# Selection-score statistics of both head groups in one VectorE pass, in a hybrid sparse-attention decoder layer

## The chip, the cores and the metric

The kernel runs on all 8 cores of one Trainium2 chip. The metric is the device time of the slowest core, in microseconds (us). The cores work alone: four batch entries, two cores to each, and a core owns 16 of the 32 query tiles (128 rows each) of its batch entry, the even or the odd ones. Both cores of a pair compute all keys and values for themselves.

A core has these engines: TensorE (PE in the profile) for matrix products, ScalarE (ACT) for exponentials and copies out of the accumulators, VectorE (DVE) for everything elementwise, GpSimd (POOL), and SyncE (SP), which issues the transfers. Each works through its own list of instructions in order and waits on semaphores for the others.

## What is computed

One normalised input feeds two attention groups, A (native sparse attention, here NSA) and B (an indexer picks 256 keys per query, here DSA), both with 8 heads in 2 key/value groups. The changed lines compute which 16 key blocks of 64 keys a query of group A may look at, from the probabilities of its attention over compressed blocks:

```python
def compressed_branch(q, kc, vc):
    ...
    s = jnp.einsum('bsgrd,bcgd->bgrsc', q, kc) * ATTN_SCALE
    p = masked_softmax(s, cmp_end[None, :] <= t[:, None])
    o = jnp.einsum('bgrsc,bcgd->bsgrd', p.astype(vc.dtype), vc)
    return o, p

def selection_indices(p_cmp):
    ...
    imp = jnp.einsum('bgrsc,cj->bgsj', p_cmp, overlap)
    t = jnp.arange(S)
    cur = t // SEL_BLOCK
    forced = (j[None, :] == 0) | (j[None, :] == cur[:, None]) | (j[None, :] == cur[:, None] - 1)
    imp = jnp.where(forced, FORCE, imp)
    imp = jnp.where(j_start[None, :] <= t[:, None], imp, NEG)
    _, idx = lax.top_k(imp, min(SEL_TOPN, n_sel))
    return idx.transpose(0, 2, 1, 3)

def dsa_branch(q, k, v, qi, ki, wi):
    ...
        logits = jnp.einsum('bthd,bsd->bths', qi_b, ki) * (IDX_DIM ** -0.5)
        score = jnp.einsum('bths,bth->bts', jax.nn.relu(logits), wi_b).astype(jnp.float32)
        score = jnp.where(key_pos[None, None, :] <= t[None, :, None], score, NEG)
        _, idx = lax.top_k(score, topk)
        ...

def hybrid_layer(...):
    ...
    o_cmp, p_cmp = compressed_branch(qn, kc_cmp, vc_cmp)
    sel_idx = selection_indices(p_cmp)
    o_sel = selected_branch(qn, ks_r, heads(vs, G), sel_idx)
    o_win = window_branch(qn, kw_r, heads(vw, G))
    o_nsa = g[..., 0:1] * o_cmp + g[..., 1:2] * o_sel + g[..., 2:3] * o_win
    ...
    o_dsa = dsa_branch(qd, kd, heads(v_d, Gd), qi_r, ki_r, wi)
    mixed = jnp.concatenate([o_nsa, o_dsa], axis=-1)
    return x + jnp.einsum('bsc,cd->bsd', mixed, w_out)
```

The sum over `r` in `imp` is over the 4 query heads of one key/value group, and each head's scores are divided by the sum over blocks first.

## The kernel before

**Two phases.** The first (to about 480 us) makes keys, values and compressed keys of all 4096 positions and keeps them on the chip. The second is the loop over the 16 query tiles of the core (`for i in range(nq)`, line 943); a query of tile i sees up to 2i+2 key tiles of 128, so work grows with i. Everything below is about this loop.

**Order.** Nothing reorders the instructions: each engine's list is the order in which the helpers (`mm`, `act`, `tt`, `ts`, `red`, `recip`, ...) are called. `Sched.op` (line 57) adds the waits: an instruction waits for the last writer of each buffer that it reads, and for writer and readers of each buffer that it writes. A wait names a point in another engine's list, so it is over when that engine has passed this point. Buffers are tracked as a whole, by objects such as `b_tmpB`. VectorE and ScalarE wait for their own last writer too. Since all operations go through helpers, the profile's lines are those of helpers: L203 matrix product, L207 transpose, L217 activation, L220 `tt` (elementwise with two inputs), L224 and L229 `ts` (with a scalar), L233 `stt`, L240 `red` (sum along the last axis), L243 `recip`.

**One round of the loop**, for tile i, in the order of the calls:

- `prep_x_back`, `prep_qi`, `prep_qproj`, `prep_idx` for tile i+1: projections of the next tile, then the indexer: ScalarE applies relu to each 128x512 product and VectorE sums four heads into `SC`.
- `selstats(i, 0)` on VectorE (line 840): the sum over blocks of each head (`red`), a floor and a reciprocal (`sm`), scores times the reciprocal (`impn`, which is `tmpA`), the sum over 4 heads (`imp`), plus the table of forced and forbidden blocks, then the 16th largest score (`max`, `match_replace`, `max` into `m8`) and a mask for the blocks below it (`nsel[0]`, a quarter of the buffer `tmpB`). `imp2`, the scratch of `match_replace`, is another quarter of `tmpB`.
- `expand(i, 0)` on ScalarE: widens that mask from blocks to keys (`negs`).
- `selstats(i, 1)` on VectorE: the same for the second group, into `nsel[1]`, which is again a part of `tmpB`.
- `prep_qnorm_dve(i+1)` and `search(i+1)` on VectorE: 15 rounds of counting for the DSA threshold of the next tile, each over all keys in `SC`.
- `dsa_branch(i, 0)`, `dsa_branch(i, 1)`: the attention of group B, on TensorE and ScalarE; per key tile two 128x512 products (scores and mask), one exponential, four small products.
- `search_final(i+1)` on VectorE (mask `negd`), `sel_branch(i, 0)`, `expand(i, 1)`, `sel_branch(i, 1)`: the selected-block attention.
- `combine_dve(i)` on VectorE: gates and sums. It reads `sm` (the reciprocals), and all outputs of attention, `OcmpA` among them, and uses `ktmp[0]` as scratch.
- `cmp_branch(i+1, g)`, `win_branch(i+1, g)`: compressed and window attention of the next tile. `cmp_branch` ends with a copy by ScalarE into `OcmpA`, which has to wait until `combine_dve(i)` has read the old content.
- `outproj(i)`: the output projection.

`selstats` of tile i is therefore behind `prep_idx(i+1)` in VectorE's list and ahead of the search. In ScalarE's list `expand(i, 0)` stands ahead of every exponential of `dsa_branch(i)`; TensorE can fill two accumulators for `dsa_branch` and then needs ScalarE. `ktmp[0]` is also the scratch of `norm_rope`, which runs on VectorE.

Of the kernel before, what the change touches and what calls it, by code (L numbers as in the profile page):

```python
# [9 lines left out]
ALU = mybir.AluOpType  # L10
# [9 lines left out]
NEGM = -30000.0  # L20
# [132 lines left out]
def build(nq=NQ, nt=NT, dbg=(), stage=99):  # L153
    nc = bass.Bass("TRN2", target_bir_lowering=False)
    S = Sched()
# [32 lines left out]
    with ExitStack() as es:  # L188
# [50 lines left out]
        def red(out, in_, op, reads, writes):  # L239
            S.op('dve', lambda e: e.tensor_reduce(out=out, in_=in_, axis=AX.X, op=op), reads, writes)  # L240

        def recip(out, in_, reads, writes):
            S.op('dve', lambda e: e.reciprocal(out=out, in_=in_), reads, writes)  # L243
# [139 lines left out]
        try:  # L383
            with ExitStack() as es1:
                def sb1(name, shape, dt=F32):
                    return es1.enter_context(nc.sbuf_tensor("s_" + name, list(shape), dt))
                alloc_scratch(sb1, 2, "a")
                xt, xn, hT, st1, cs, kbuf, ktmp, ktmp2, kst, kst2, krot = (SCR[n_] for n_ in
                    ["xt", "xn", "hT", "st1", "cs", "kbuf", "ktmp", "ktmp2", "kst", "kst2", "krot"])
                b_xt, b_xn, b_hT, b_st, b_cs, b_kbuf, b_ktmp, b_ktmp2, b_kst, b_krot = (SCR["b_" + n_] for n_ in  # L390
                    ["xt", "xn", "hT", "st1", "cs", "kbuf", "ktmp", "ktmp2", "kst", "krot"])
# [193 lines left out]
            with ExitStack() as es2:  # L585
# [5 lines left out]
                for nm, shape, dt in [("xn", [128, 1024], BF16), ("hT", [128, 8, 128], BF16),  # L591
# [9 lines left out]
                xt, xn, hT, st1, cs, ktmp, ktmp2, kst, kst2 = (SCR[n_] for n_ in  # L601
                    ["xt", "xn", "hT", "st1", "cs", "ktmp", "ktmp2", "kst", "kst2"])
                b_xt, b_xn, b_hT, b_st, b_cs, b_ktmp, b_ktmp2, b_kst = (SCR["b_" + n_] for n_ in
                    ["xt", "xn", "hT", "st1", "cs", "ktmp", "ktmp2", "kst"])
# [14 lines left out]
                b_G = [Buf("G%d" % k) for k in range(2)]  # L619
# [22 lines left out]
                tab = [sb2("tab%d" % k, [128, 64]) for k in range(2)]  # L642
                b_tab = [Buf("tab%d" % k) for k in range(2)]
                OcmpA = sb2("OcmpA", [128, 8, 128])
# [3 lines left out]
                Ocmp = [OcmpA[:, g * 4:(g + 1) * 4, :] for g in range(2)]  # L648
# [3 lines left out]
                b_Ocmp = [Buf("Ocmp%d" % g) for g in range(2)]  # L652
# [3 lines left out]
                sm = sb2("sm", [128, 16])  # L656
                b_sm = Buf("sm")
                imp = sb2("imp", [128, 64])
                b_imp = Buf("imp")
                m8 = sb2("m8", [128, 16])  # L660
                b_m8 = Buf("m8")
                thr = sb2("thr", [128, 4])
                b_thr = Buf("thr")
                tmpA = sb2("tmpA", [128, 4, 64])
                tmpB = sb2("tmpB", [128, 4, 64])
                b_tmpA, b_tmpB = Buf("tmpA"), Buf("tmpB")
                impn, b_impn = tmpA, b_tmpA
                imp2 = tmpB[:, 0, :]
                nsel = [tmpB[:, 1 + g, :] for g in range(2)]
                b_nsel = [b_tmpB, b_tmpB]  # L670
# [166 lines left out]
                               ct == 0 and r == 0, ct == ncts - 1 and r == 3, [b_ET[e], b_VcA], [b_PB[ob]])  # L837
                    act(Ocmp[g], PB[ob][:, :].rearrange("p (a b) -> p a b", b=128), AF.Copy, [b_PB[ob]], [b_Ocmp[g]])

                def selstats(i, g):  # L840
                    pp = i % 2
                    red(sm[:, 0:4], Ocmp[g][:, :, 64:128], ALU.add, [b_Ocmp[g]], [b_sm])
                    ts('dve', sm[:, 0:4], sm[:, 0:4], 1e-30, None, ALU.max, None, [b_sm], [b_sm])
                    recip(sm[:, 4 + 4 * g:8 + 4 * g], sm[:, 0:4], [b_sm], [b_sm])
                    tt('dve', impn[:], Ocmp[g][:, :, 64:128], sm[:, 4 + 4 * g:8 + 4 * g].unsqueeze(2).to_broadcast([128, 4, 64]),
                       ALU.mult, [b_Ocmp[g], b_sm], [b_impn])
                    red(imp[:], impn[:].rearrange("p r j -> p j r"), ALU.add, [b_impn], [b_imp])
                    tt('dve', imp[:], imp[:], tab[pp][:], ALU.add, [b_imp, b_tab[pp]], [b_imp])
                    S.op('dve', lambda e: e.max(out=m8[:, 0:8], in_=imp[:]), [b_imp], [b_m8])
                    S.op('dve', lambda e: e.match_replace(out=imp2, in_to_replace=m8[:, 0:8], in_values=imp[:],  # L850
                                                          imm_value=-3.0e38), [b_imp, b_m8], [b_imp, b_tmpB])
                    S.op('dve', lambda e: e.max(out=m8[:, 8:16], in_=imp2), [b_imp, b_tmpB], [b_m8])
                    ts('dve', nsel[g], imp[:], m8[:, 15:16], NEGM, ALU.is_lt, ALU.mult, [b_imp, b_m8], [b_nsel[g]])

                def expand(i, g):
                    nkeys = (2 * i + 2) * 128
# [29 lines left out]
                def combine_dve(i):  # L886
                    pp = i % 2
                    Gv = G[pp][:].rearrange("p (h b) -> p h b", b=3)
                    cA = kq[1]
                    cB = ktmp[0]  # L890
                    b_cA, b_cB = b_kq[1], b_ktmp[0]
                    rO = [b_Ocmp[0], b_Ocmp[1]]
                    tt('dve', coef[:, 0:8], sm[:, 4:12], Gv[:, :, 0], ALU.mult, [b_sm, b_G[pp]], [b_coef])
                    recip(coef[:, 8:16], OselA[:, :, 64], b_Osel, [b_coef])
                    tt('dve', coef[:, 8:16], coef[:, 8:16], Gv[:, :, 1], ALU.mult, [b_coef, b_G[pp]], [b_coef])
                    recip(coef[:, 16:24], OwinA[:, :, 64], b_Owin, [b_coef])
                    tt('dve', coef[:, 16:24], coef[:, 16:24], Gv[:, :, 2], ALU.mult, [b_coef, b_G[pp]], [b_coef])
                    recip(coef[:, 24:32], OdsaA[:, :, 64], b_Odsa, [b_coef])

                    def bc(a):  # L900
                        return coef[:, a:a + 8].unsqueeze(2).to_broadcast([128, 8, 64])
                    tt('dve', cA[:], OcmpA[:, :, 0:64], bc(0), ALU.mult, rO + [b_coef], [b_cA])
                    tt('dve', cB[:], OselA[:, :, 0:64], bc(8), ALU.mult, b_Osel + [b_coef], [b_cB])
                    tt('dve', cA[:], cA[:], cB[:], ALU.add, [b_cA, b_cB], [b_cA])
                    tt('dve', cB[:], OwinA[:, :, 0:64], bc(16), ALU.mult, b_Owin + [b_coef], [b_cB])
                    tt('dve', cA[:], cA[:], cB[:], ALU.add, [b_cA, b_cB], [b_cA])
                    tt('dve', mixed[:, 0:512], cA[:].rearrange("p a b -> p (a b)"), Zs[pp][:, 0:512], ALU.mult,
                       [b_cA, b_Zs[pp]], [b_mixed])
                    tt('dve', cB[:], OdsaA[:, :, 0:64], bc(24), ALU.mult, b_Odsa + [b_coef], [b_cB])
                    tt('dve', mixed[:, 512:1024], cB[:].rearrange("p a b -> p (a b)"), Zs[pp][:, 512:1024], ALU.mult,  # L910
                       [b_cB, b_Zs[pp]], [b_mixed])
# [31 lines left out]
                for i in range(nq):  # L943
                    nxt = i + 1 < nq
                    if nxt:
                        prep_x_back(i + 1)
                        prep_qi(i + 1)
                        prep_qproj(i + 1)
                        prep_idx(i + 1)
                    selstats(i, 0)  # L950
                    expand(i, 0)
                    selstats(i, 1)
                    if nxt:
                        prep_qnorm_dve(i + 1)
                        search(i + 1)
                    dsa_branch(i, 0)
                    dsa_branch(i, 1)
                    if nxt:
                        search_final(i + 1)
                    sel_branch(i, 0)  # L960
                    expand(i, 1)
                    sel_branch(i, 1)
                    if nxt:
                        prep_qnorm_pe(i + 1)
                    combine_dve(i)
                    if i + 2 < nq:
                        prep_x_front(i + 2)
                    if nxt:
                        cmp_branch(i + 1, 0)
                        cmp_branch(i + 1, 1)  # L970
                        win_branch(i + 1, 0)
                        win_branch(i + 1, 1)
                    outproj(i)
# [120 lines left out]
```

How the kernel before makes its waits and increments, by code:

```python
        def run(name, eng):  # L108
            idx = 0
            for item in self.ops[name]:
                if item[0] == 'wait':
                    key, val = item[1], item[2]
                    if isinstance(key, tuple):
                        eng.wait_ge(dma_sems[key[1]], val)
                    else:
                        eng.wait_ge(sems[key], bisect.bisect_right(refl[key], val))
                elif item[0] == 'op':
                    idx += 1
                    inst = item[1](eng)
                    if idx in ref[name]:
                        inst.then_inc(sems[name], 1)
                else:
                    item[1](eng).then_inc(dma_sems[item[2]], 16)
# [17 lines left out]
        @block.sync  # L141
        def _(e):
            run('sp', e)
            for k in range(NDMA + NSW):
                if self.dma_tgt[k] > 0:
                    e.wait_ge(dma_sems[k], self.dma_tgt[k])
```

## Time and profile before

| | us |
|---|---|
| median of 2 runs | 2661.79 |
| lowest and highest | 2658.7, 2664.88 |
| the profiled execution's own time | 2661.5 |
| its span (slowest core, number 5) | 2659.7 |
| spans of the 8 cores | 2633.5 to 2659.7 |
| busy of the span: PE, ACT, DVE, POOL | 63%, 58%, 54%, 6% |

The profile is of one execution, seen on its slowest core. The span runs from the first to the last instruction of that core; the execution's own time is 1.8 us longer. Busy time is time in instructions; an engine that waits is idle, and the trace names what ended a wait. A row of the timeline or of the groups reads: line, engine, operation, output<-inputs, shapes as partitions x elements. Times in brackets are idle time of the engine just before, with what released it.

### The profile page before, as it was taken

How to read it: one execution, taken by the hardware profiler on the slowest of the kernel's cores; microseconds unless marked ns; L12 is line 12 of the kernel's file. 1: busy time of each engine (PE TensorE's matmuls, PEld its weight loads, DVE VectorE, ACT ScalarE, POOL GpSimd, SP SyncE). 2: the span in 40 equal slices, each digit the busy share in tenths (PEclk: the TensorE clock that was granted, in tenths of full speed). 3: DMA queues.
4: the chain of work that ended last, by engine and by line, in shares of the span. 5: the costliest groups of instructions: out<-in, count | busy, mean ns of one | idle time of the engine just before them, and what ended most of it. 6: DMA issues, size and time to landing. Idle time of an engine off the chain costs nothing.

```text
span 2659.7 us, 39668 instructions; the slowest of 8 cores (2633.5 to 2659.7 us)
## 1 busy us (share of the span) xinstructions
PE 1680.3 (63%) x11118; PEld 701.9 (26%) x11118; DVE 1444.5 (54%) x2525; ACT 1532.7 (58%) x3052; POOL 147.4 (6%) x186
## 2 busy tenths in 40 slices
PE   1566666544655666665866666675766667667686
PEld 1333344211222222222222222222322222213232
DVE  1556541256447457484838384764828648459301
ACT  1555541544545556565656666666766667667575
POOL 0111110000000000000000000000000000000000
PEclk9888875666866787786768788787987879869898
DMA  4343330000000000000000000000000000000000
GB/s 132 107 118 114 119 114 29 11 27 11 27 16 11 27 17 11 17 12 17 12 17 11 17 12 17 11 1 17 12 17 11 1 17 11 1 17 1 17 1 9
DMA packets 37653, 77.50 MB, mean 29 GB/s; under 512 B 6720, under 2 KB 16064, under 8 KB 37184
## 3 DMA queue, kind: packets, MB, share of 16 engines
q1 hardware_dynamic: 37440, 74.98, 9.1%
q8 instruction: 95, 1.56, 0.2%
q14 instruction: 118, 0.97, 0.1%
HBM read 66.57 MB, written 8.39 MB: 28 GB/s over the span
## 4 chain that ended last, share of the span: by engine, by line
PE 32%; ACT 28%; DVE 16%; issue 13%; DMA 7%; ACTq 1%; POOL 1%; DVEq 1%; SPq 1%; POOLq 0%
PE p_pb L203 31%; ACT s_ET L217 18%; DMA s_xta<-x_all 6%; DVE s_SC L233 6%; DVE s_junk L226 4%; ACT s_negs L217 2%; ACT L217 1%; ACT s_xna L217 1%; ACT s_hTb L217 1%; ACTq L116 1%; PE p_t L207 1%; DVEq L116 1%; DVE s_kq L220 1%; ACT s_kq L217 1%; POOL s_ktmp2b L220 1%
## 5 line engine op out<-in xcount | busy, mean ns | idle before, releaser
L217 ACT ACTIVATE s_ET<-p_pb 128x512 bf16<-128x512 f32 (+2 forms) x1860 | 987.9, 542 | 445.1 <-PE p_pb L203 350.6
L226 DVE TENSOR_SCALAR_CACHE_REDUCE s_junk<-s_SC,s_thr 128x512 uint8<-128x512 f32 (+14 forms) x225 | 587.7, 2612 | 29.2 <-DVE s_thr L233 1.3
L203 PE MATMUL p_pb<-s_Vaug,s_ET 128*128 128x65 bf16 x5072 | 376.2, 199 | 339.3 <-ACT s_ET L217 323.9
L203 PEld LDWEIGHTS p_pb<-s_Vaug,s_ET 128*128 128x128 bf16 x5072 | 258.4, 100 | 878.2 <-issue 872.7
L203 PE MATMUL p_pb<-s_QnT,s_KT 128*128 128x512 bf16 x724 | 305.9, 423 | 0.0
L203 PE MATMUL p_pb<-s_i,s_negs 128*128 128x512 bf16 x544 | 220.6, 406 | 37.5 <-ACT s_negs L217 37.5
L203 PE MATMUL p_pb<-s_QdT,s_KT 128*128 128x512 bf16 x544 | 231.3, 425 | 0.0
L203 PE MATMUL p_pb<-s_i,s_negd 128*128 128x512 bf16 x544 | 230.2, 423 | 0.0
L203 PE MATMUL p_pb<-s_KT,s_QiT 128*128 128x512 bf16 (+1 forms) x288 | 152.1, 541 | 99.5 <-ACT s_ET L217 66.1
L203 PE MATMUL p_pb<-s_wQb,s_hTb 128*128 128x512 bf16 (+1 forms) x640 | 156.5, 402 | 87.1 <-ACT s_ET L217 64.3
L220 POOL TENSOR_TENSOR s_ktmp2b<-s_kq,s_csb 128x256 f32<-128x256 f32 (+1 forms) x96 | 75.6, 787 | 1860.2 <-ACT s_wi L217 1106.9
L233 DVE SCALAR_TENSOR_TENSOR s_SC<-s_ET,s_wi,s_SC 128x512 f32<-128x512 bf16 (+1 forms) x216 | 155.8, 721 | 33.7 <-ACT s_ET L217 18.0
L220 DVE TENSOR_TENSOR s_xtb<-p_pb,s_xtb 128x512 f32<-128x512 f32 x32 | 22.1, 692 | 263.4 <-PE p_pb L203 246.8
L203 PE MATMUL p_pb<-s_wKb,s_hTa 128*128 128x448 bf16 (+2 forms) x768 | 156.8, 372 | 0.0
L224 DVE TENSOR_SCALAR s_SC<-s_ET,s_wi 128x512 f32<-128x512 bf16 (+1 forms) x72 | 33.9, 471 | 189.5 <-ACT s_ET L217 183.6
L203 PE MATMUL p_pb<-s_VcA,s_ET 128*128 128x128 bf16 x192 | 28.1, 301 | 149.2 <-ACT s_ET L217 149.2
L217 ACT ACTIVATE s_negs<-s_tmpB 128x256 bf16<-128x256 f32 (+15 forms) x32 | 64.4, 2014 | 91.6 <-DVE s_tmpB L229 91.6
L203 PEld LDWEIGHTS p_pb<-s_wQb,s_hTb 128*128 128x128 bf16 x640 | 64.0, 105 | 172.1 <-issue 135.1
L203 PEld LDWEIGHTS p_pb<-s_wKb,s_hTa 128*128 128x128 bf16 x768 | 85.9, 114 | 61.2 <-issue 32.2
L217 ACT ACTIVATE s_xna<-s_xta 128x1024 bf16<-128x1024 f32 x32 | 33.9, 1060 | 103.3 <-DMA s_xta<-x_all 103.2
L243 DVE RECIPROCAL s_coef<-s_OselA 128x8 f32<-128x8 f32 x16 | 3.3, 204 | 156.4 <-ACT s_OselA L217 155.2
L203 PEld LDWEIGHTS p_pb<-s_KT,s_QiT 128*128 128x128 bf16 x288 | 28.6, 103 | 219.7 <-issue 219.7
(143 smaller groups left out, 2048.5 us busy)
## 6 DMA issues: line engine op xcount, KB each, us to landing
s_xta<-x_all SPq DMA_DIRECT2D x32, 512.0 KB, 4.9
s_xtb<-x_own SPq DMA_DIRECT2D x32, 512.0 KB, 3.8
s_wst<-wQ SPq DMA_DIRECT2D x32, 291.5 KB, 3.1
s_wst<-w SPq DMA_DIRECT2D x32, 256.0 KB, 2.7
y<-s_xtb SPq DMA_DIRECT2D x16, 512.0 KB, 2.9
s_wst<-wO SPq DMA_DIRECT2D x16, 256.0 KB, 2.8
s_csa<-cs_all SPq DMA_DIRECT2D x32, 64.0 KB, 1.9
s_w1b<-wK SPq DMA_DIRECT2D x1, 1632.0 KB, 8.3
```

The costliest lines, as they stand in the source:

```text
L116: eng.wait_ge(sems[key], bisect.bisect_right(refl[key], val))
L203: S.op('pe', lambda e: e.matmul(out, lhsT=lhsT, rhs=rhs, start=start, stop=stop, skip_group_check=True), reads, writes)
L207: S.op('pe', lambda e: e.transpose(out=out, in_=in_, identity=ident[:]), list(reads) + [b_const], writes)
L217: S.op('act', lambda e: e.activation(out=out, in_=in_, func=func, **kw), reads, writes)
L220: S.op(eng, lambda e: e.tensor_tensor(out=out, in0=in0, in1=in1, op=op), reads, writes)
L224: S.op(eng, lambda e: e.tensor_scalar(out=out, in0=in0, scalar1=s1, scalar2=None, op0=op0), reads, writes)
L226: S.op(eng, lambda e: e.tensor_scalar(out=out, in0=in0, scalar1=s1, scalar2=None, op0=op0, op1=op1, accum_out=accum_out), reads, writes)
L233: S.op('dve', lambda e: e.scalar_tensor_tensor(out=out, in0=in0, scalar=scalar, in1=in1, op0=op0, op1=op1), reads, writes)
L243: S.op('dve', lambda e: e.reciprocal(out=out, in_=in_), reads, writes)
```

## The change

One function `selstats2(i)` takes the place of `selstats(i, 0)` and `selstats(i, 1)`. The first six steps (sum, floor, reciprocal, product, sum over heads, table) run once on both groups, with 8 heads in one instruction; the product goes to `ktmp[0]` and the summed scores to `tmpA`, where group g is at elements 128g to 128g+63. The four steps of the selection (max, replace, max, mask) run once for each group as before. Reciprocals now lie in `sm[:, 8:16]`. In the loop the call of `selstats2` stands ahead of `expand(i, 0)`.

```diff
--- before.py
+++ after.py
@@ -837,20 +837,25 @@
                                ct == 0 and r == 0, ct == ncts - 1 and r == 3, [b_ET[e], b_VcA], [b_PB[ob]])
                     act(Ocmp[g], PB[ob][:, :].rearrange("p (a b) -> p a b", b=128), AF.Copy, [b_PB[ob]], [b_Ocmp[g]])
 
-                def selstats(i, g):
+                def selstats2(i):
                     pp = i % 2
-                    red(sm[:, 0:4], Ocmp[g][:, :, 64:128], ALU.add, [b_Ocmp[g]], [b_sm])
-                    ts('dve', sm[:, 0:4], sm[:, 0:4], 1e-30, None, ALU.max, None, [b_sm], [b_sm])
-                    recip(sm[:, 4 + 4 * g:8 + 4 * g], sm[:, 0:4], [b_sm], [b_sm])
-                    tt('dve', impn[:], Ocmp[g][:, :, 64:128], sm[:, 4 + 4 * g:8 + 4 * g].unsqueeze(2).to_broadcast([128, 4, 64]),
-                       ALU.mult, [b_Ocmp[g], b_sm], [b_impn])
-                    red(imp[:], impn[:].rearrange("p r j -> p j r"), ALU.add, [b_impn], [b_imp])
-                    tt('dve', imp[:], imp[:], tab[pp][:], ALU.add, [b_imp, b_tab[pp]], [b_imp])
-                    S.op('dve', lambda e: e.max(out=m8[:, 0:8], in_=imp[:]), [b_imp], [b_m8])
-                    S.op('dve', lambda e: e.match_replace(out=imp2, in_to_replace=m8[:, 0:8], in_values=imp[:],
-                                                          imm_value=-3.0e38), [b_imp, b_m8], [b_imp, b_tmpB])
-                    S.op('dve', lambda e: e.max(out=m8[:, 8:16], in_=imp2), [b_imp, b_tmpB], [b_m8])
-                    ts('dve', nsel[g], imp[:], m8[:, 15:16], NEGM, ALU.is_lt, ALU.mult, [b_imp, b_m8], [b_nsel[g]])
+                    U = OcmpA[:, :, 64:128]
+                    impn8 = ktmp[0]
+                    impg = tmpA[:].rearrange("p (g a) j -> p g (a j)", g=2)[:, :, 0:64]
+                    red(sm[:, 0:8], U, ALU.add, b_Ocmp, [b_sm])
+                    ts('dve', sm[:, 0:8], sm[:, 0:8], 1e-30, None, ALU.max, None, [b_sm], [b_sm])
+                    recip(sm[:, 8:16], sm[:, 0:8], [b_sm], [b_sm])
+                    tt('dve', impn8[:], U, sm[:, 8:16].unsqueeze(2).to_broadcast([128, 8, 64]), ALU.mult,
+                       b_Ocmp + [b_sm], [b_ktmp[0]])
+                    red(impg, impn8[:].rearrange("p (g r) j -> p g j r", g=2), ALU.add, [b_ktmp[0]], [b_tmpA])
+                    tt('dve', impg, impg, tab[pp][:].unsqueeze(1).to_broadcast([128, 2, 64]), ALU.add, [b_tmpA, b_tab[pp]], [b_tmpA])
+                    for g in range(2):
+                        ig = impg[:, g, :]
+                        S.op('dve', lambda e, ig=ig: e.max(out=m8[:, 0:8], in_=ig), [b_tmpA], [b_m8])
+                        S.op('dve', lambda e, ig=ig: e.match_replace(out=imp2, in_to_replace=m8[:, 0:8], in_values=ig,
+                                                                     imm_value=-3.0e38), [b_tmpA, b_m8], [b_tmpB])
+                        S.op('dve', lambda e: e.max(out=m8[:, 8:16], in_=imp2), [b_tmpB], [b_m8])
+                        ts('dve', nsel[g], ig, m8[:, 15:16], NEGM, ALU.is_lt, ALU.mult, [b_tmpA, b_m8], [b_nsel[g]])
 
                 def expand(i, g):
                     nkeys = (2 * i + 2) * 128
@@ -890,7 +895,7 @@
                     cB = ktmp[0]
                     b_cA, b_cB = b_kq[1], b_ktmp[0]
                     rO = [b_Ocmp[0], b_Ocmp[1]]
-                    tt('dve', coef[:, 0:8], sm[:, 4:12], Gv[:, :, 0], ALU.mult, [b_sm, b_G[pp]], [b_coef])
+                    tt('dve', coef[:, 0:8], sm[:, 8:16], Gv[:, :, 0], ALU.mult, [b_sm, b_G[pp]], [b_coef])
                     recip(coef[:, 8:16], OselA[:, :, 64], b_Osel, [b_coef])
                     tt('dve', coef[:, 8:16], coef[:, 8:16], Gv[:, :, 1], ALU.mult, [b_coef, b_G[pp]], [b_coef])
                     recip(coef[:, 16:24], OwinA[:, :, 64], b_Owin, [b_coef])
@@ -947,9 +952,8 @@
                         prep_qi(i + 1)
                         prep_qproj(i + 1)
                         prep_idx(i + 1)
-                    selstats(i, 0)
+                    selstats2(i)
                     expand(i, 0)
-                    selstats(i, 1)
                     if nxt:
                         prep_qnorm_dve(i + 1)
                         search(i + 1)
```

The instructions of TensorE, ScalarE, GpSimd and SyncE are the same ones in the same order. On VectorE, in the loop's round for tile 2, the list from the selection of group 0 on read thus before (L849, L850 and L852 are `max`, `match_replace`, `max`; s_m is `m8`):

```order
L849 MAX s_m<-s_imp 128x8 [waits s_dve]
L850 MATCH_REPLACE s_tmpB<-s_m,s_imp 128x64 [waits s_dve]
L852 MAX s_m<-s_tmpB 128x8 [waits s_dve]
L229 TENSOR_SCALAR s_tmpB<-s_imp,s_m 128x64 [waits s_dve]
L240 TENSOR_REDUCE s_sm<-s_OcmpA 128x4
L224 TENSOR_SCALAR s_sm<-s_sm 128x4 [waits s_dve]
L243 RECIPROCAL s_sm<-s_sm 128x4 [waits s_dve]
L220 TENSOR_TENSOR s_tmpA<-s_OcmpA,s_sm 128x256 [waits s_dve]
L240 TENSOR_REDUCE s_imp<-s_tmpA 128x64 [waits s_dve]
L220 TENSOR_TENSOR s_imp<-s_imp,s_tab 128x64 [waits s_dve]
L849 MAX s_m<-s_imp 128x8 [waits s_dve]
L850 MATCH_REPLACE s_tmpB<-s_m,s_imp 128x64 [waits s_dve,s_act]
```

and of the changed kernel, from the shared sum over heads on:

```order
L240 TENSOR_REDUCE s_tmpA<-s_ktmpb 128x2x64 [waits s_dve]
L220 TENSOR_TENSOR s_tmpA<-s_tmpA,s_tab 128x2x64 [waits s_dve,d3]
L854 MAX s_m<-s_tmpA 128x8 [waits s_dve]
L855 MATCH_REPLACE s_tmpB<-s_m,s_tmpA 128x64 [waits s_dve]
L857 MAX s_m<-s_tmpB 128x8 [waits s_dve]
L229 TENSOR_SCALAR s_tmpB<-s_tmpA,s_m 128x64 [waits s_dve]
L854 MAX s_m<-s_tmpA 128x8 [waits s_dve]
L855 MATCH_REPLACE s_tmpB<-s_m,s_tmpA 128x64 [waits s_dve]
L857 MAX s_m<-s_tmpB 128x8 [waits s_dve]
L229 TENSOR_SCALAR s_tmpB<-s_tmpA,s_m 128x64 [waits s_dve]
L220 TENSOR_TENSOR s_kq<-s_kq,s_qst 128x512
```

The list is 6 instructions shorter in each tile, the selection of group 1 now follows directly on that of group 0, and its wait for ScalarE (s_act) is gone.

On ScalarE, in the same round, from the last relu of the indexer to the second `expand`, before:

```order
L217 ACTIVATE s_ET<-p_pb 128x512 [waits s_pe,s_act,s_dve] x6
L217 ACTIVATE s_negs<-s_tmpB 128x768 [waits s_dve]
L217 ACTIVATE s_ET<-p_pb 128x512 [waits s_pe,s_act] x6
L217 ACTIVATE s_OdsaA<-p_pb 128x260 [waits s_pe]
L217 ACTIVATE s_ET<-p_pb 128x512 [waits s_pe,s_act] x6
L217 ACTIVATE s_OdsaA<-p_pb 128x260 [waits s_pe]
L217 ACTIVATE s_ET<-p_pb 128x512 [waits s_pe,s_act] x6
L217 ACTIVATE s_OselA<-p_pb 128x260 [waits s_pe]
L217 ACTIVATE s_negs<-s_tmpB 128x768 [waits s_dve]
```

and now:

```order
L217 ACTIVATE s_ET<-p_pb 128x512 [waits s_pe,s_act,s_dve] x6
L217 ACTIVATE s_negs<-s_tmpB 128x768 [waits s_dve]
L217 ACTIVATE s_ET<-p_pb 128x512 [waits s_pe,s_act] x6
L217 ACTIVATE s_OdsaA<-p_pb 128x260 [waits s_pe]
L217 ACTIVATE s_ET<-p_pb 128x512 [waits s_pe,s_act] x6
L217 ACTIVATE s_OdsaA<-p_pb 128x260 [waits s_pe]
L217 ACTIVATE s_ET<-p_pb 128x512 [waits s_pe,s_act] x6
L217 ACTIVATE s_OselA<-p_pb 128x260 [waits s_pe]
L217 ACTIVATE s_negs<-s_tmpB 128x768
```

The order is the same. The second `expand` has lost its wait for VectorE, because the first one now waits for the last write to `tmpB`, which is the mask of group 1.

## Rows read from the trace of the kernel before

**Rows 1.** The page: span, and busy time of each engine

```profile
span 2659.7 us, 39668 instructions; the slowest of 8 cores (2633.5 to 2659.7 us)
PE 1680.3 (63%) x11118; PEld 701.9 (26%) x11118; DVE 1444.5 (54%) x2525; ACT 1532.7 (58%) x3052; POOL 147.4 (6%) x186
```

**Rows 2.** Waits: engine, line, awaited: us in total, times, longest us

```profile
DVE s_coef L243 <- ACT s_OselA L217: 155.2, 7, 112.5
ACT s_negs L217 <- DVE s_tmpB L229: 91.6, 16, 9.0
ACT s_OcmpA L217 <- DVE s_kq L220: 76.2, 7, 18.2
```

**Rows 3.** Timeline of tile 9 (start us, us, instruction): VectorE, ScalarE, TensorE

```profile
1537.41 0.63 PE L203 MATMUL p_pb<-s_i,s_negd 128*128 128x512 bf16 x1
1538.10 0.41 DVE L240 TENSOR_REDUCE s_sm<-s_OcmpA 128x4 f32<-128x256 f32 x1
1540.79 0.23 DVE L849 MAX8 s_m<-s_imp 128x8 f32<-128x64 f32 x1
1541.84 0.25 DVE L229 TENSOR_SCALAR s_tmpB<-s_imp,s_m 128x64 f32<-128x64 f32 x1
1542.01 0.41 DVE L240 TENSOR_REDUCE s_sm<-s_OcmpA 128x4 f32<-128x256 f32 x1
1542.19 2.34 ACT L217 ACTIVATE s_negs<-s_tmpB 128x2560 bf16<-128x2560 f32 x1 [5.24 <-DVE s_tmpB L229]
1545.93 0.68 DVE L220 TENSOR_TENSOR s_kq<-s_kq,s_qst 128x512 f32<-128x512 f32 x1
1546.58 0.38 PE L203 MATMUL p_pb<-s_Vaug,s_ET 128*128 128x65 bf16 x4 [8.54 <-ACT s_ET L217]
```

**Rows 4.** Timeline, ScalarE: the copy into OcmpA at the end of tiles 0, 5, 6, 7

```profile
572.04 0.60 ACT L217 ACTIVATE s_OcmpA<-p_pb 128x512 f32<-128x512 f32 x1 [18.15 <-DVE s_kq L220]
...
1082.45 0.60 ACT L217 ACTIVATE s_OcmpA<-p_pb 128x512 f32<-128x512 f32 x1 [6.35 <-DVE s_kq L220]
...
1203.20 0.60 ACT L217 ACTIVATE s_OcmpA<-p_pb 128x512 f32<-128x512 f32 x1 [2.70 <-DVE s_kq L220]
...
1336.06 0.60 ACT L217 ACTIVATE s_OcmpA<-p_pb 128x512 f32<-128x512 f32 x1 [0.88 <-PE p_pb L203]
```

**Rows 5.** Groups by form, VectorE, from 600 us: count | busy us, mean ns | idle

```profile
L240 DVE TENSOR_REDUCE s_imp<-s_tmpA 128x64 f32<-128x256 f32 x30 | 17.6, 586 | 3.1
L220 DVE TENSOR_TENSOR s_tmpA<-s_OcmpA,s_sm 128x256 f32<-128x256 f32 x30 | 12.8, 425 | 3.3 <-DVE s_sm L243 0.3
L240 DVE TENSOR_REDUCE s_sm<-s_OcmpA 128x4 f32<-128x256 f32 x30 | 12.4, 412 | 0.0
L220 DVE TENSOR_TENSOR s_kq<-s_OcmpA,s_coef 128x512 f32<-128x512 f32 x15 | 10.4, 692 | 1.6
L220 DVE TENSOR_TENSOR s_imp<-s_imp,s_tab 128x64 f32<-128x64 f32 x30 | 6.8, 225 | 4.5 <-DVE s_imp L240 3.0
L243 DVE RECIPROCAL s_sm<-s_sm 128x4 f32<-128x4 f32 x30 | 5.3, 178 | 3.4 <-DVE s_sm L224 0.5
L224 DVE TENSOR_SCALAR s_sm<-s_sm 128x4 f32<-128x4 f32 x30 | 5.1, 170 | 3.2
L243 DVE RECIPROCAL s_coef<-s_OwinA 128x8 f32<-128x8 f32 x15 | 3.1, 204 | 1.5
```

**Rows 6.** Windows of tile 9: us, busy of PE PEld DVE ACT POOL, PEclk, DMA, GB/s

```profile
1536.00:1539.00 3.00, 2.04 (x5) 0.51 (x5) 2.48 (x7) 0.66 (x2) 0.00 (x0) 0.50 0.00 0
...
1545.00:1548.00 3.00, 1.42 (x11) 0.87 (x12) 2.55 (x7) 1.95 (x4) 0.39 (x1) 0.50 0.00 0
...
1554.00:1557.00 3.00, 2.32 (x25) 0.99 (x24) 2.11 (x3) 2.17 (x4) 0.65 (x1) 1.00 0.18 52
```

**Rows 7.** Timeline, ScalarE, tile 15: exponentials before and after the clock rises

```profile
2530.26 0.60 ACT L217 ACTIVATE s_ET<-p_pb 128x512 bf16<-128x512 f32 x1 [0.48 <-PE p_pb L203]
...
2533.75 0.60 ACT L217 ACTIVATE s_ET<-p_pb 128x512 bf16<-128x512 f32 x1 [0.21 <-PE p_pb L203]
```

## Prediction

> **What bounds the kernel now.** I read the busy shares first: no engine is near full, VectorE with 54% least of the three big ones [rows 1]. So the kernel is a chain of waits, and what a VectorE edit is worth depends on who waits for that instruction. Next the waits in total [rows 2]. Three belong together. ScalarE waits before `expand(i, 0)` in all 16 tiles, 91.6 us. It waits before the copy into `OcmpA`, which needs `combine_dve`, in only 7 tiles, 76.2 us. And VectorE's combine waits for ScalarE's last `OselA` in 7 other tiles, 155.2 us, of which 112.5 in tile 15, where there is no search. So the end of a round has two regimes.
>
> The copies into `OcmpA` in order of tiles show them [rows 4]. In tile 0 ScalarE stood 18.15 us until VectorE had done the search and read `OcmpA`; this falls to 6.35 in tile 5 and 2.70 in tile 6. In tile 7 the same copy waits 0.88 us for TensorE, VectorE long done. The search grows more slowly with i than the attention beside it. **Tiles 0 to 6 are set by VectorE's list, tiles 7 to 15 by ScalarE and TensorE.**
>
> The start of a round is alike in both. In tile 9 [rows 3] VectorE begins `selstats` at 1538.10, writes the mask of group 0 from 1541.84, and ScalarE starts `expand` at 1542.19 after 5.24 us of idleness. TensorE has filled its two accumulators by 1538 and resumes at 1546.58, after 8.54 us in which it waited. Here all wait for one mask. The second `selstats`, 1542.01 to 1545.93, lies beside `expand` and the attention, and nobody on ScalarE or TensorE waits for it before half of `sel_branch` is done.
>
> **What changes on VectorE.** Before, a first pass costs 4.09 us from start to `expand` (1542.19 - 1538.10), and both passes together 7.83 (1545.93 - 1538.10) [rows 3]. Of the shared steps, one old pass is busy 412 + 170 + 178 + 425 + 586 + 225 = 1996 ns [rows 5]. The new ones, doubled in width:
>
> - Product of 128x512: 692 ns, there is a row. The difference 692 - 425 = 267 ns is the price of 256 more elements [rows 5], and I use it below.
> - First sum, 128x8 of 512 elements: 412 + 267 = 679.
> - Floor on 8 columns: 174, next to 170 on 4. Reciprocal on 8 columns: 204, a row.
> - Sum over heads, 512 elements with a stride into 128 results: no row has this. It took 586 for 256 elements into 64 results, 174 more than the contiguous sum of as many. From below the surplus stays: 586 + 267 = 853. From above everything doubles: 1172. I take 1027, which is 586 + 267 + 174, since the surplus goes with elements or results and both double.
> - Table on 128 elements: 225 + 64/256 of 267 = 292.
>
> Together 3068, so the shared part is 1072 ns longer than one old pass (898 to 1217 by the bounds), and the number of steps and of gaps between them is the same.
>
> The four steps of a selection took 1541.84 + 0.25 + 0.10 - 1540.79 = 1.40 us with their gaps (0.10 from the mask's end to `expand`) [rows 3]. There are two of them now, and the second starts only when the first mask is written, because it reuses `m8`. ScalarE's `expand(i, 0)` comes after both, since both masks are parts of the one tracked buffer `tmpB`: the second `expand` no longer has any wait, so the first must have it. **The first mask is used 1.07 + 1.40 = 2.47 us later**, 6.56 instead of 4.09 (2.30 to 2.62 by the bounds). VectorE's next work, `prep_qnorm_dve`, can start 0.18 us before that, as the second pass did before `expand` (1542.01 against 1542.19), since it doesn't need the mask: after 6.38 us, **1.45 us earlier than 7.83** (1.30 to 1.62).
>
> The Trainium skill has both sides in Perfetto Trace Analysis, Optimizing Scalar/DVE Operations: grouping into larger operations helps if the engine is saturated, but where Vector is not saturated and causes bubbles on others, breaking up instructions may let work finish sooner. By its first half all tiles would gain; by its second the change is the wrong way round for all of them. The rows above give each half its own tiles.
>
> **On the path.** Tiles 0 to 5: VectorE's list sets the end. ScalarE's 2.47 us later fit into its wait of 6.35 or more [rows 4]. Gain 6 x 1.45 = 8.7 us.
> Tile 6: VectorE is ready 1.45 earlier, but ScalarE's own time of arrival, now 2.70 ahead, moves to 0.23 ahead of the old release, and then it needs the 0.88 that tile 7 shows for TensorE [rows 4]: a loss of 0.65.
> Tiles 7 to 15: `expand`, the attention and all behind it start 2.47 later and nothing in ScalarE's list can be done meanwhile. The 1.45 that VectorE gains lengthen its wait before the combine. Loss 9 x 2.47 = 22.2.
>
> What else moves: `ktmp[0]` as scratch is next written by `norm_rope` on VectorE itself, no new wait. The wait of the second selection for `expand` goes; it was short and only where masks are wide, in tiles where VectorE doesn't set the end: nothing. In tiles 0 to 5 that earlier start is paid out in full, as search, combine, copy, window attention and projection follow without another engine's slack. No transfer and no instruction of other engines moves.
>
> Sum: -8.7 + 0.65 + 22.2 = +14.2 us. The profiled execution took 2661.5, which is 0.3 under the median of the runs, so the forecast is **2675.7, I say 2676**, 0.5% slower. A measurement of this kernel can tell about 2% from no change, so this counts as no change.
>
> **The clock.** TensorE's granted clock is 0.50, the level of 1.2 GHz, before the stall, during it, and as work resumes; the window 8 us after the resumption has 1.00, the level of 2.4 GHz [rows 6]. Since it is at the lower level when the stall begins, 2.47 us more of stall have no level to lose. At the low level a key tile takes 0.60 + 0.48 = 1.08 us, at the high one 0.81 [rows 7].
> The Trainium skill, TensorE: Matmul & The Clock Gate, HAM oscillation, says that idle gaps between bursts of products throttle the clock, so that the next burst starts cold. By that rule the stall would cost 2.47 us a tile and a cold start that is paid already; the trace agrees that the burst after the stall starts at 0.50. Whether a longer gap keeps it cold for longer no run here shows yet; that is a rival below.
>
> **Rivals.**
>
> *All tiles gain* (8%). The critical list is VectorE's everywhere and the stall of ScalarE is made up later: -16 x 1.45 = -23.2, so 2638. For it: the waits in tiles 0 to 6. Against it: ScalarE's 0.88 us for TensorE in tile 7 and the 8.54 us stall of TensorE. It also needs ScalarE to have idle time to give back in the late tiles.
>
> *The longer stall costs clock* (15%), the case on the slower side. The time at the low level after the resumption grows, by one mechanism: TensorE stands longer before `dsa_branch`, and its rise comes later than the stall alone shifts it. Each us more at the low level costs 1 - 0.81/1.08 = 0.25 us. With 10 us more in each of the 9 late tiles it is 9 x 2.5 = 22.5 on top: 2698, 1.4% slower. To pass 2% in all, 53 us, it must add 39 us, that is 17 us at the low level in each late tile. It decides if the rise comes some 25 us after the resumption instead of 8. Against it: the level is already low.
>
> *ScalarE is not held up by the second mask* (4%), the change's order notwithstanding, so that only the shared part delays it: 9 x 1.07 = 9.6 less 7 x 1.45 = 10.2, about nothing, 2661.
>
> **Numbers.** The forecast has the other 73%. Its own uncertainty: the bounds of the strided sum move it by 9 x 0.17 + 6 x 0.17 = 2.6 us either way, a regime border that shifts by one tile moves it by 3.9, and the time at which the clock rises in a tile is not fixed, which I set at 5 to 8 us over all tiles from the two runs, 6 us apart, and cores up to 26 us apart [rows 1]. That gives 2664 to 2688. The range takes in *about nothing* and most of the clock case: **2658 to 2694**. Faster by over 2% needs 53 us where the whole of both passes on VectorE is 16 x 7.83 = 125, of which 23 are saved: 1%. Slower by over 2% is the tail of the clock case: 3%. Within 2%: 96%.
>
> **What would show it.** VectorE's instructions fall from 2525 by 96 to 2429. ScalarE's wait for `tmpB` grows from 91.6 to 91.6 + 16 x 2.47 = 131 us. Its wait before `OcmpA` falls by 1.45 + 2.47 = 3.9 in each of tiles 0 to 5 and vanishes in tile 6: from 76.2 to about 50, in 6 tiles. VectorE's wait for `OselA` grows by 3.9 in each of the 7 tiles, 9 to 15. The sum over heads takes about 1.03 us. Tiles 0 to 5 are shorter by 1.45 us each, tiles 7 to 15 longer by 2.47. I am wrong if `expand` starts within 4.5 us of the first sum, if late tiles are not longer, or if the clock in the windows after the stall rises later than now.

## Result and profile after

The change made the kernel slightly slower, about as forecast.

| | before | changed |
|---|---|---|
| median, us | 2661.18 (12 runs) | 2678.10 (13 runs) |
| lowest to highest | 2654.44 to 2666.71 | 2668.57 to 2688.36 |
| ratio to before | 1 | 1.006, 95% interval 1.0043 to 1.0077 |
| spans of the cores in the profiled execution | 2633.5 to 2659.7 | 2653.1 to 2677.1 |

The forecast was 2676 with a range of 2658 to 2694, and no change by the bound of 2%. The loss is below 2% but its interval excludes no change and any gain. All ratios here compare the executions in which neither half of the chip ran over 1% longer at a lower clock, while the medians are of all executions, so a ratio isn't quite the quotient of the medians.

The page of the changed kernel, span and busy time; the slowest core is number 4 here, and it was 5 before [rows 1]:

```profile
span 2677.1 us, 39280 instructions; the slowest of 8 cores (2653.1 to 2677.1 us)
PE 1652.0 (62%) x10938; PEld 700.6 (26%) x11118; DVE 1430.6 (53%) x2429; ACT 1531.5 (57%) x3052; POOL 147.4 (6%) x186
```

VectorE does 96 instructions and 13.9 us of work less, and the kernel takes longer. (The smaller number of PE records is no change of the program: TensorE's list is the same, and some matmul records are missing from this trace.) The waits, in the order of [rows 2]:

```profile
DVE s_coef L243 <- ACT s_OselA L217: 186.6, 8, 117.2
ACT s_negs L217 <- DVE s_tmpB L229: 119.0, 15, 8.2
ACT s_OcmpA L217 <- DVE s_kq L220: 50.1, 6, 15.0
```

ScalarE's wait for the mask rose from 91.6 us to 119.0 in 15 tiles; in tile 15 the same wait of 12.80 us is put down to another VectorE instruction, which makes 131.8 in all. Its wait for the combine fell from 76.2 to 50.1, and from 7 tiles to 6. Both are what the time of the first mask and the length of VectorE's list, put together, should give.

The timeline of tile 9 in the changed kernel, VectorE, ScalarE and TensorE, to lay beside [rows 3] (start, us, instruction):

```profile
1537.19 0.68 DVE L240 TENSOR_REDUCE s_sm<-s_OcmpA 128x8 f32<-128x512 f32 x1
...
1540.94 0.23 DVE L854 MAX8 s_m<-s_tmpA 128x8 f32<-128x64 f32 x1
...
1542.00 0.25 DVE L229 TENSOR_SCALAR s_tmpB<-s_tmpA,s_m 128x64 f32<-128x64 f32 x1
1542.35 0.23 DVE L854 MAX8 s_m<-s_tmpA 128x8 f32<-128x64 f32 x1
...
1543.41 0.25 DVE L229 TENSOR_SCALAR s_tmpB<-s_tmpA,s_m 128x64 f32<-128x64 f32 x1
1543.58 0.69 DVE L220 TENSOR_TENSOR s_kq<-s_kq,s_qst 128x512 f32<-128x512 f32 x1
1543.76 2.33 ACT L217 ACTIVATE s_negs<-s_tmpB 128x2560 bf16<-128x2560 f32 x1 [7.71 <-DVE s_tmpB L229]
...
1548.13 0.38 PE L203 MATMUL p_pb<-s_Vaug,s_ET 128*128 128x65 bf16 x4 [11.00 <-ACT s_ET L217]
```

From the first sum to `expand` it is now 1543.76 - 1537.19 = 6.57 us (4.09 before), and to the next work on VectorE 6.39 (7.83 before). The mask of group 0 is written at 1542.25, but ScalarE starts only after the mask of group 1. TensorE's wait grew from 8.54 to 11.00 us.

Groups by form, VectorE, from 600 us on, the new forms beside [rows 5]:

```profile
L240 DVE TENSOR_REDUCE s_tmpA<-s_ktmpb 128x128 f32<-128x512 f32 x15 | 15.3, 1019 | 1.5
L220 DVE TENSOR_TENSOR s_ktmpb<-s_OcmpA,s_sm 128x512 f32<-128x512 f32 x15 | 10.4, 692 | 1.6
L240 DVE TENSOR_REDUCE s_sm<-s_OcmpA 128x8 f32<-128x512 f32 x15 | 10.2, 679 | 0.0
L220 DVE TENSOR_TENSOR s_tmpA<-s_tmpA,s_tab 128x128 f32<-128x128 f32 x15 | 4.4, 292 | 2.6 <-DVE s_tmpA L240 2.6
```

The copies into `OcmpA` at the end of tiles 0, 5, 6 and 7, ScalarE, beside [rows 4]:

```profile
580.67 0.60 ACT L217 ACTIVATE s_OcmpA<-p_pb 128x512 f32<-128x512 f32 x1 [14.97 <-DVE s_kq L220]
...
1087.48 0.60 ACT L217 ACTIVATE s_OcmpA<-p_pb 128x512 f32<-128x512 f32 x1 [2.72 <-DVE s_kq L220]
...
1206.46 0.60 ACT L217 ACTIVATE s_OcmpA<-p_pb 128x512 f32<-128x512 f32 x1 [0.88 <-PE p_pb L203]
...
1336.94 0.60 ACT L217 ACTIVATE s_OcmpA<-p_pb 128x512 f32<-128x512 f32 x1 [0.88 <-PE p_pb L203]
```

Tile 6 has changed sides: its copy now waits for TensorE, as tile 7's did.

**Where the time went, tile by tile.** To compare two profiles without the chance of which core was slowest, I took the time between the second copies into `OcmpA` of successive tiles, on each of the 8 cores, and averaged over the cores. The difference of the changed kernel to the one before, in us:

```
work ahead of tile 0   +5.0   (no instruction of it is changed)
tiles 0 to 5           -0.45 +0.18 -1.16 -0.06 -1.90 -1.36   sum  -4.8   forecast  -8.7
tile 6                 -0.19                                            forecast  +0.65
tiles 7 to 15          +1.95 +0.40 +2.78 +2.82 +3.33 +2.01
                       +4.41 +1.47 +3.49                     sum +22.7   forecast +22.2
```

The part that the change can reach makes +17.7, where the forecast was +14.2.

These sums have an error of some us. In the profile of before, cores 4 to 7 have a mean granted clock of 0.791 to 0.796 and cores 0 to 3 one of 0.810 to 0.812; the changed kernel has 0.800 to 0.806 on all. On cores 0 to 3 alone the three sums are -2.5, +0.2 and +24.7, together +22.4.

### The profile page after: what moved, and what is told of

The parts are those of the page before. It is cut to its first block, busy times and chain, and to the rows that moved or that the text cites. A ratio compares the mean times of both kernels' runs of the same rounds, so it can differ in the third digit from the quotient of the medians.

```text
span 2677.1 us, 39280 instructions; the slowest of 8 cores (2653.1 to 2677.1 us)
## 1 busy us (share of the span) xinstructions
PE 1652.0 (62%) x10938; PEld 700.6 (26%) x11118; DVE 1430.6 (53%) x2429; ACT 1531.5 (57%) x3052; POOL 147.4 (6%) x186
## 4 chain that ended last, share of the span: by engine, by line
PE 30%; ACT 26%; DVE 19%; issue 14%; DMA 7%; POOL 1%; ACTq 1%; DVEq 1%; SPq 1%; POOLq 0%
PE p_pb L203 29%; ACT s_ET L217 16%; DMA s_xta<-x_all 6%; DVE s_SC L233 6%; DVE s_junk L226 5%; ACT L217 1%; ACT s_xna L217 1%; ACT s_hTb L217 1%; ACTq L116 1%; ACT s_negs L217 1%; DVEq L116 1%; DVE s_kq L220 1%; POOL s_ktmp2b L220 1%; PE p_t L207 1%; ACT s_kq L217 1%
## 5 line engine op out<-in xcount | busy, mean ns | idle before, releaser
L203 PE MATMUL p_pb<-s_QnT,s_KT 128*128 128x512 bf16 x645 | 269.4, 418 | 0.0
L203 PE MATMUL p_pb<-s_KT,s_QiT 128*128 128x512 bf16 (+1 forms) x282 | 146.4, 531 | 105.5 <-ACT s_ET L217 71.4
L203 PE MATMUL p_pb<-s_QdT,s_KT 128*128 128x512 bf16 x488 | 206.8, 424 | 0.0
L203 PE MATMUL p_pb<-s_wQb,s_hTb 128*128 128x512 bf16 (+1 forms) x624 | 148.7, 389 | 91.5 <-ACT s_ET L217 67.9
L217 ACT ACTIVATE s_negs<-s_tmpB 128x256 bf16<-128x256 f32 (+15 forms) x32 | 64.4, 2011 | 131.8 <-DVE s_tmpB L229 119.0
```

What stands on the lines that cost most here:

```text
L203: S.op('pe', lambda e: e.matmul(out, lhsT=lhsT, rhs=rhs, start=start, stop=stop, skip_group_check=True), reads, writes)
L217: S.op('act', lambda e: e.activation(out=out, in_=in_, func=func, **kw), reads, writes)
```

## Experiments

All are compared with the kernel before. The table has the median, the ratio with its 95% interval, and the same sums by tiles from the profiles, averaged over 8 cores, always against the one profile of before.

| run | us (runs) | ratio | ahead | tiles 0 to 5 | 6 | 7 to 15 |
|---|---|---|---|---|---|---|
| order_only | 2698.79 (4) | 1.0117 (1.0027 to 1.0206) | -0.9 | +1.4 | +1.1 | +36.4 |
| split_mask | 2661.91 (10) | 0.9999 (0.9970 to 1.0027) | +0.6 | -6.4 | -1.8 | +8.5 |
| hybrid7 | 2655.61 (10) | 0.9961 (0.9930 to 0.9991) | -1.4 | -6.2 | -0.6 | -1.0 |
| pad_ahead | 2675.66 (10) | 1.0042 (1.0010 to 1.0073) | +1.1 | -1.1 | -0.2 | +16.1 |
| pad_behind | 2659.10 (10) | 0.9981 (0.9943 to 1.0018) | +3.9 | -1.2 | -0.2 | -3.9 |
| pad_early | 2677.88 (10) | 1.0057 (1.0023 to 1.0090) | +2.1 | +13.4 | -0.4 | -4.4 |
| move_before | 2622.07 (4) | 0.9841 (0.9778 to 0.9905) | +4.6 | +0.6 | -1.0 | -43.1 |
| move_after | 2611.32 (4) | 0.9808 (0.9747 to 0.9869) | +11.5 | -6.3 | -2.0 | -43.2 |
| move_before_5 | 2633.81 (6) | 0.9849 (0.9801 to 0.9897) | +15.4 | +1.9 | -0.8 | -39.2 |
| move_after_5 | 2615.09 (6) | 0.9785 (0.9738 to 0.9831) | +5.7 | -6.4 | -2.0 | -43.6 |

The kernel before took 2662.81 beside the first three and `move_before`, 2668.5 beside the two `_5` runs, and 2664.17 beside the others. The column "ahead" is work that none of these kernels changes. It differs from profile to profile by 17 us, and so does a part of every time above. Where a kernel leaves the tiles of a column as they were, its number is the error of the comparison: -1.0, -3.9 and -4.4 for tiles 7 to 15 in `hybrid7`, `pad_behind` and `pad_early`, and -1.1 and -1.2 for tiles 0 to 5 in `pad_ahead` and `pad_behind`.

**order_only.** One part of the change alone: both statistics passes, and so both masks, before the first `expand`, nothing batched.

```diff
                     selstats(i, 0)
-                    expand(i, 0)
                     selstats(i, 1)
+                    expand(i, 0)
```

> The kernel before with the second statistics pass moved ahead of the first expand, nothing batched: the order part of the change alone. Theory (the time at which ScalarE gets the first mask): the mask is used 8.01 us after the first sum instead of 4.09, since the masks share one tracked buffer, so tiles 7 to 15 pay 9 x 3.92 = 35 us, tile 6 about 2, tiles 0 to 5 nothing: about 2698. Rival (the wide instructions or the scratch they share cost the time): no wide instruction here, so 2661. Rival (the longer stall keeps TensorE's clock low for longer): more than in proportion to the stall, above 2710.

Measured 2698.79. The late tiles lose 36.4 us, the sum said 35. The wait in front of `expand` in tile 9, ScalarE:

```profile
1540.65 2.34 ACT L217 ACTIVATE s_negs<-s_tmpB 128x2560 bf16<-128x2560 f32 x1 [9.07 <-DVE s_tmpB L229]
```

It was 5.24 and is longer by 3.83. With no wide instruction in the kernel the loss is larger than the change's, so the rival of wide instructions is out. It is in proportion to the added wait, which speaks against the clock. (Here cores 0 to 3 have the lower clock, 0.790 to 0.795; its cores 4 to 7 against cores 0 to 3 of before give +35.4.)

**split_mask.** The changed kernel, but `expand` of group 0 waits for its own mask alone.

```diff
-                b_nsel = [b_tmpB, b_tmpB]
+                b_nsel = [Buf("nsel0"), Buf("nsel1")]
```

> The changed kernel with the two masks tracked as buffers of their own, so that the first expand waits for mask 0 alone. The VectorE list is the changed one. Theory: expand starts 5.16 us after the first sum (4.09 before, about 6.7 changed); tiles 7 to 15 lose 9 x 1.07 = 9.6 instead of 22, tiles 0 to 6 gain 5 to 9: 2661 to 2666. Rival (the wide instructions themselves, or VectorE's list as such): stays at 2678.

Measured 2661.91. The late tiles' loss shrinks from 22.7 to 8.5 us (9.6 expected) with VectorE's list unchanged. In tile 9 ScalarE waits thus:

```profile
1527.48 2.34 ACT L217 ACTIVATE s_negs<-s_tmpB 128x2560 bf16<-128x2560 f32 x1 [6.30 <-DVE s_tmpB L229]
```

6.30 is 1.06 more than 5.24, the price of the shared steps that I had put at 1.07. The remaining 1.41 of the changed kernel's 7.71 were the wait for the mask of the other group.

**hybrid7.** The batched pass where VectorE sets the end, the separate passes where it doesn't.

```diff
-                    selstats2(i)
-                    expand(i, 0)
+                    if i < 7:
+                        selstats2(i)
+                        expand(i, 0)
+                    else:
+                        selstats(i, 0)
+                        expand(i, 0)
+                        selstats(i, 1)
```

> The batched pass in tiles 0 to 6, the two separate passes in tiles 7 to 15. Theory of two regimes: tiles 0 to 6 keep the gain (4.8 us by the two profiles over all cores, 8.7 by my sum), tiles 7 to 15 are as before: 2653 to 2657. Rival (all tiles lose a little by batching, or none gains): 2661 or more.

Measured 2655.61, faster than before by 0.4% with an interval that excludes no change. Tiles 0 to 6 gain 6.8, the late ones are level (-1.0).

**pad_ahead, pad_behind, pad_early.** The same useless work of 2.37 us on VectorE in three places: ahead of the first pass in tiles 7 to 15, behind the second in the same tiles, and behind the second in tiles 0 to 5.

```diff
+                    if i >= 7:    # pad_early: i < 6
+                        for _ in range(3):
+                            tt('dve', ktmp[0][:], ktmp[0][:], ktmp[0][:], ALU.mult, [b_ktmp[0]], [b_ktmp[0]])
                     selstats(i, 0)
                     expand(i, 0)
                     selstats(i, 1)
```

> The kernel before with three useless dependent products of 128x512 on VectorE, 0.79 us each with their gap, 2.37 us in all, ahead of the first statistics pass in tiles 7 to 15. The output is not changed. Theory: the mask comes 2.37 us later, 9 x 2.37 = 21 us: 2683. Rival (the cost of the change in these tiles comes from something else than the time of the mask): unchanged at 2662.

> The same three products in the same tiles 7 to 15, but behind the second statistics pass. Theory: VectorE has 4 us or more to spare from there to the combine in these tiles, so nothing: 2662. Rival (VectorE's busy time counts in every tile): 2683.

> The same three products behind the second statistics pass in tiles 0 to 5 alone. Theory: VectorE's list sets the end there, so all 6 x 2.37 = 14 us show: 2676. If only a part of VectorE's time counts in these tiles, as the smaller gain of tiles 0 to 5 in the profiles (4.8 instead of 8.7 us) may mean: 2670.

Measured 2675.66, 2659.10 and 2677.88. The same instructions cost nothing behind the mask in the late tiles, 13.4 us (of 14.2) in the early ones, and ahead of the mask in the late tiles 16.1 against the profile of before. That is less than 21. But the two kernels whose late work is in effect that of before show -3.9 and -4.4 there, so the profile of before may have about 4 us of its own in these tiles; against `pad_behind` the cost is 16.1 + 3.9 = 20.0. The medians say the same less sharply: `pad_ahead` is 11.5 us over before (2.7 to 19.4 by its interval, where 21 was expected) and 16.6 over `pad_behind`, and `pad_early` is 13.7 over before. The correction isn't for this run alone: with it the changed kernel's late loss is 22.7 + 3.9 = 26.6, and by `hybrid7` it is 23.7. The wait for the mask by the profile of `pad_ahead`, beside [rows 2]:

```profile
ACT s_negs L217 <- DVE s_tmpB L229: 110.5, 16, 10.8
```

91.6 + 9 x 2.37 is 112.9.

**move_before and move_after.** If the mask's time is what costs, the wait can go: `dsa_branch` does not read the mask. Both versions have `expand(i, 0)` between the two halves of `dsa_branch`, the first with the separate passes, the second with the batched one.

```diff
-                    expand(i, 0)
 ...
                     dsa_branch(i, 0)
+                    expand(i, 0)
                     dsa_branch(i, 1)
```

> The kernel before with the first expand moved behind the DSA attention of group 0, which does not need the mask. Theory: ScalarE and TensorE no longer wait for the mask at all; tiles 7 to 15 gain the 5.24 us of ScalarE idleness each, 47 us, less where VectorE's list becomes the bound (tiles 7 and 8 have 4 to 6 us to spare): 2614 to 2622, tiles 0 to 6 unchanged. Rival (the stall is made up elsewhere, ScalarE and TensorE are not the path there): 2661. Rival (clock): with the stall gone TensorE's clock rises sooner, another 1 to 2 us a tile: below 2605.

> The changed kernel with the first expand moved behind the DSA attention of group 0. Theory: nobody waits for the first mask any more, so the late use costs nothing, and the 1.45 us that VectorE saves in a tile count wherever its list sets the end, now tiles 0 to 8: against the kernel before with the same move (2622) another 9 to 13 us less, 2609 to 2613. Rival (the gain of batching does not reach the end): 2622, the same as that kernel. Rival (batching costs in the late tiles by itself): 2635.

Measured 2622.07 and 2611.32. In the profile of `move_before`, ScalarE in tile 9, from the last relu of the indexer to the moved `expand`:

```profile
1533.68 0.38 ACT L217 ACTIVATE s_ET<-p_pb 128x256 bf16<-128x256 f32 x1 [0.29 <-DVE s_SC L233]
1534.49 1.28 ACT L217 ACT_TABLE_LOAD   x1 [0.43 <-PE p_pb L203]
...
1552.94 0.39 ACT L217 ACTIVATE s_OdsaA<-p_pb 128x260 f32<-128x260 f32 x1 [0.52 <-PE p_pb L203]
1553.23 2.33 ACT L217 ACTIVATE s_negs<-s_tmpB 128x2560 bf16<-128x2560 f32 x1
```

`expand` waits for nothing, and the exponentials start where 5.24 us of idleness stood. The late tiles gain 43 us of the 47. The waits of both kernels, `move_before` first:

```profile
ACT s_OcmpA L217 <- DVE s_kq L220: 107.2, 9, 17.8
```

```profile
ACT s_OcmpA L217 <- DVE s_kq L220: 103.0, 9, 19.3
```

Nine tiles instead of 7 now end on VectorE's list, tiles 7 and 8 among them, as the theory said. With four runs each the intervals are wide, and the two had not run side by side, so both ran again together:

> The batched kernel with the moved expand again, in more rounds and on the same chip as the next run. Theory: 2611 and about 10 us faster than the next run, 1.8 to 2.1% faster than the kernel before. Rival (batching adds nothing once the expand is moved): within 3 us of the next run.

> The unbatched kernel with the moved expand again, in more rounds. Theory: 2620 to 2623, 1.5 to 1.6% faster than the kernel before. Rival as for the run above: 2611 to 2614.

Measured 2615.09 (ratio 0.9785, 0.9738 to 0.9831) and 2633.81 (0.9849, 0.9801 to 0.9897), 6 runs each, where the kernel before took 2668.5. Batching is worth 19 us here and 11 in the first pair. The first two profiles give it 7.9 in tiles 0 to 6 (-8.3 against -0.4) and nothing in tiles 7 to 15. The second two give it 9.5 in tiles 0 to 6 and 4.4 in tiles 7 to 15, where `move_before_5` had a lower clock on cores 4 to 7 (0.793 to 0.801); on cores 0 to 3 it is 1.7. The unchanged work ahead took 9.7 us longer in the profile of `move_before_5`, so the 19 us aren't all of batching. So its sign is shown, and its size is between 8 and 19 us. With `expand` moved, the batched pass is the best version of all: 1.9% and 2.2% faster than the kernel before in its two measurements.

## Why the prediction was right, step by step

**The latency of the first mask.** The forecast was 6.56 us instead of 4.09; all 8 cores show 6.57 in nearly every tile. Each duration without a row held too: the sum over heads took 1019 ns for a forecast of 1027 (its bounds were 853 and 1172), the table 292 for 292, the first sum 679 for 679. 1.40 of the 2.47, the second selection, stem from the shared tracked buffer, and `split_mask` removed just these.

**VectorE's own gain.** Forecast 6.38 instead of 7.83, measured 6.39.

**Two regimes.** The map was read off one wait per tile, and `pad_ahead`, `pad_behind` and `pad_early` confirm it by an independent route: the same 2.37 us count or not by place and tile. Tiles 7 to 15 lost 22.7 for a forecast of 22.2. That it is so close is in part chance: by the other references above the loss is 23.7 to 27.

**Tiles 0 to 5 gained too little**, 4.8 instead of 8.7 us in the profiles, and tile 6 lost nothing instead of 0.65. The term at fault is that VectorE's earlier start "is paid out in full" in these tiles. The step itself held: from the first sum to the next work each of these tiles is 1.3 to 1.8 us shorter, 8.9 in all, and from there to the copy nothing is lost. What differs is the stretch of unchanged work between the last copy of a tile and the next statistics pass. Windows of this stretch in tile 1, before (core 5) and changed (core 4): us, busy times, PEclk, DMA:

```profile
574.00:611.90 37.90, 23.86 (x130) 9.97 (x128) 12.37 (x25) 22.09 (x67) 0.93 (x2) 0.86 0.08 28
```

```profile
582.60:625.20 42.60, 29.11 (x127) 11.57 (x128) 12.42 (x25) 22.13 (x67) 0.93 (x2) 0.70 0.07 25
```

VectorE and ScalarE do the same work in the same time, and TensorE takes 29.11 instead of 23.86 us at a mean granted clock of 0.70 instead of 0.86. Over all cores this stretch is 2.0 us longer in tile 1 and 0.9 in tile 3, and it is 0.2 shorter in tile 4; over tiles 0 to 5 it is 4.2 longer. It is no chance of one profile: `split_mask` and `hybrid7`, which batch in the same tiles, have it 2.0 and 1.2 longer in tile 1, 0.9 both in tile 3, and gained 6.4 and 6.2 in tiles 0 to 5, while `pad_behind`, which doesn't batch, has it 0.5 and 0.4 shorter. By the clock records TensorE is at the lower level for 18.7 us of the stretch in tile 1 and 18.2 in tile 3 in the changed kernel (mean of 8 cores), against 11.1 and 13.5 in `pad_behind`. So by the profile of before about half to three quarters of VectorE's gain arrives (about 1 us less by `pad_behind`), and the rest goes where TensorE's clock is lower. Why the clock is lower there when the pass is batched was not tried and stays open.

**The slower rival, clock.** It did not come in the size that this rival gave it. The window of 3 us that lies 8 us behind TensorE's resumption has the higher level again, as in [rows 6]:

```profile
1539.00:1542.00 3.00, 0.00 (x0) 0.00 (x0) 2.31 (x8) 0.00 (x0) 0.00 (x0) 0.50 0.00 0
1546.00:1549.00 3.00, 0.87 (x6) 0.50 (x7) 0.70 (x2) 2.46 (x4) 1.16 (x2) 0.50 0.00 0
1555.00:1558.00 3.00, 2.58 (x24) 0.87 (x23) 2.66 (x5) 2.26 (x4) 0.00 (x0) 1.00 0.49 180
```

And in `order_only`, with 3.9 us more of stall a tile, the late tiles lost 36.4 for 35.3 by the stall alone. Over all of tiles 7 to 15, from the start of `expand` to the clock's rise it is 9.3 us in the changed kernel, 8.8 to 9.1 in `pad_early`, `pad_behind` and `hybrid7` (means of 8 cores), and 8.5 on cores 0 to 3 of before: later by under 1 us. A few us may be the clock's all the same: these tiles spend 516 us at the lower level in the changed kernel, 485 in `hybrid7` and 473 in `pad_behind`. The stalls account for 22 of the 31 to 43 us more; the other 9 to 21, at the 0.25 us each of the prediction, would be 2 to 5 us, an estimate.

**All tiles gain** failed for the reason given against it. Once the wait was taken away, batching no longer cost the late tiles anything (`move_after` -43.2 against -43.1), but it gave them nothing either. **Not held up by the second mask** was what the dependence tracking excluded; built on purpose as `split_mask`, it gave 2661.91 for the 2661 of that rival.

The Trainium skill (Perfetto Trace Analysis, Optimizing Scalar/DVE Operations) says that grouping can help if the engine is saturated, and that breaking up may help if Scalar or Vector is not saturated but makes others wait. Tiles 7 to 15, which lost 22.7 us by grouping, agree with its second half. Its condition can't be read from the busy share here: on core 5 of before VectorE is busy for 49 to 62% of tiles 0 to 6, which gained, and for 60 to 63% of tiles 7 to 14, which lost. What told the two apart was the wait at the end of the tile.

## What to carry to other kernels

Before batching small steps of two results, ask when the first result is used: batching shortens the engine's list and delays the first consumer, here by 2.47 us to save 1.45. Which of the two counts is read from one wait at the end of each round, and it may change in the middle of a loop whose parts grow at different rates. Look also at what the wait is tracked by (here one buffer object for two masks cost 1.41 of the 2.47 us), and whether the consumer must stand where it stands: moving it was worth 35 to 41 us, and the batching lost 17.

## What the runs showed of the hardware

Two things I had not expected.

The work ahead of the loop, the same instructions in all kernels, took between 1.4 us less and 15.4 us more than in the profile of before, as a mean over 8 cores, with a standard deviation of 4 to 16 us between the cores of a profile. That is as much as the effect studied, and why the medians needed ten runs and the profiles a comparison by tiles.

VectorE stands idle before `search_final` although all it waits for is long past (in tile 14 the last product that reads `negd` starts at 2431.7, 37 us before VectorE falls idle), and the idleness grows with the tile. Kernel before, tiles 0 and 14:

```profile
569.12 0.49 DVE L229 TENSOR_SCALAR s_negd<-s_SC,s_thr 128x512 bf16<-128x512 f32 x1 [0.38 <-DVE s_thr L224]
...
2473.28 2.35 DVE L229 TENSOR_SCALAR s_negd<-s_SC,s_thr 128x4096 bf16<-128x4096 f32 x1 [4.23 <-PE p_pb L203]
```

The program issues a wait for each product that read `negd`: 4 in tile 0, 60 in tile 14. 4.23 us over 60 waits is 0.07 us for a wait that is already met, by this reading; no run here tested it.
